# A hybrid decoder layer on one Trainium2 chip: from feature-major to token-major tiles

**Profiler page.** How to read it: one execution, slowest core, us unless ns; L and a number is a source line. 1 busy time by engine, 2 the same in 40 slices (tenths; PEclk the granted TensorE clock), 3 DMA queues, 4 the chain that set the end, 5 groups by cost and what they waited for, 6 DMA issues and landing times.

```text
span 1137.2 us, 21286 instructions; the slowest of 8 cores (1134.1 to 1137.2 us)
## 1 busy us (share of the span) xinstructions
PE 981.6 (86%) x5049; PEld 447.7 (39%) x5142; DVE 566.2 (50%) x879; ACT 449.2 (40%) x823; POOL 74.3 (7%) x79
## 2 busy tenths in 40 slices
PE   2269878889999988996999999987999999997872
PEld 0025444535454533342444444432444444433331
DVE  4287668662333311577766402318666404136765
ACT  3245555578878778465100001123000101035443
POOL 1020000000000000000000111110000111100000
PEclk9999999999999988996999999997999999998996
DMA  9826233200202150014356699992556899980223
GB/s 221 195 23 50 22 30 30 37 5 3 39 4 38 54 134 1 2 18 58 49 78 77 78 147 145 144 149 28 75 75 75 97 146 144 142 122 1 75 75 148
DMA packets 119354, 86.23 MB, mean 76 GB/s; under 512 B 21384, under 2 KB 109704, under 8 KB 118456
## 3 DMA queue, kind: packets, MB, share of 16 engines
q0 software_dynamic: 109232, 61.35, 45.2%
q1 hardware_dynamic: 10000, 23.52, 6.5%
HBM read 137.72 MB, written 8.49 MB: 129 GB/s over the span
## 4 chain that ended last, share of the span: by engine, by line
PE 71%; DVE 13%; issue 7%; ACT 4%; SPq 3%; DMA 2%; DVEq 0%; ACTq 0%
PE ps L388 71%; DVE X L406 4%; DVE hT L406 4%; SPq L450 3%; DVE ZO L406 3%; ACT RS L397 2%; DMA X<-maskS 2%; DVE RE L406 1%; DVE RO L406 1%; DVE RS L406 1%; ACT L397 1%; ACT DT L397 0%; ACT SQ L397 0%; ACT ZO L397 0%; ACT PT L397 0%
## 5 line engine op out<-in xcount | busy, mean ns | idle before, releaser
L388 PE MATMUL ps<-X,WS 128*128 128x512 bf16 x1594 | 386.7, 385 | 21.0 <-DVE X L406 11.0
L388 PE MATMUL ps<-ZO,WS 128*128 128x512 bf16 x1379 | 318.5, 380 | 1.5
L388 PEld LDWEIGHTS ps<-X,WS 128*128 128x128 bf16 x1632 | 159.1, 99 | 212.9 <-issue 48.3
L397 ACT ACTIVATE PT<-ps 128x512 bf16<-128x512 f32 (+3 forms) x382 | 185.7, 548 | 46.4 <-PE ps L388 40.7
L388 PEld LDWEIGHTS ps<-ZO,WS 128*128 128x128 bf16 x1408 | 138.0, 98 | 161.7 <-issue 2.4
L397 ACT ACTIVATE SQ<-ps 128x512 bf16<-128x512 f32 x64 | 37.9, 597 | 288.4 <-PE ps L388 155.2
L406 DVE COPY X<-ps 128x512 f32<-128x512 f32 x40 | 27.7, 691 | 190.7 <-PE ps L388 190.7
L388 PE MATMUL ps<-SQ,ONESB 128*128 128x512 bf16 x159 | 71.4, 462 | 55.8 <-ACT SQ L397 49.4
L435 POOL DMA_DIRECT2D WS<-w_ff x48 | 50.6, 1054 | 647.4 <-PE ps L388 647.4
L388 PE MATMUL ps<-PT,ZO 128*128 128x512 bf16 (+3 forms) x216 | 65.8, 340 | 10.3 <-DVE ZO L406 7.3
L388 PE MATMUL ps<-ZO 128*128 128x256 bf16 (+6 forms) x221 | 68.4, 339 | 1.5 <-ACT PT L397 0.3
(11 more groups left out here) (71 smaller groups left out, 739.3 us busy)
## 6 DMA issues: line engine op xcount, KB each, us to landing
WS<-w_ff POOLq DMA_DIRECT2D x48, 1024.0 KB, 12.0
hT<-xT SPq DMA_DIRECT2D x4, 2048.0 KB, 25.7
yT<-hT SPq DMA_DIRECT2D x3, 2048.0 KB, 6.9
hT<-xT SPq DMA_DIRECT2D x4, 1024.0 KB, 11.9
WS<-w_in POOLq DMA_DIRECT2D x13, 256.0 KB, 8.2
WS<-w_out POOLq DMA_DIRECT2D x2, 1024.0 KB, 11.1
WS<-w_gate POOLq DMA_DIRECT2D x2, 1024.0 KB, 12.1
yT<-hT SPq DMA_DIRECT2D x8, 256.0 KB, 2.3
```

Source lines behind the costliest of these rows:

```text
L388: return pr.add("pe", lambda e: e.matmul(out, lhsT, rhs, start=start, stop=stop, skip_group_check=True), reads, writes, cost=c)
L397: return lambda e: e.activation(out, in_, func, **kw)
```

**Starting point.**

| | before |
|---|---|
| time, median of 3 runs | 1137.93 us (1137.67 to 1138.4) |
| the profiled execution: span of its slowest core | 1137.2 us (cores 1134.1 to 1137.2) |
| TensorE matmul busy | 981.6 us (86%) |
| VectorE busy | 566.2 us (50%) |
| ScalarE busy | 449.2 us (40%) |
| GpSimd busy | 74.3 us (7%) |
| chain that ended last | PE 71%, DVE 13%, issue 7%, ACT 4% |
| HBM read, written | 137.72 MB, 8.49 MB |
| mean granted TensorE clock, share of full | 0.963 to 0.966 |

**Reference program.**

```python
a = rms_norm(x, g_attn_pre)
fq, fk, fv, ff, sq, sk, sv = split(a @ w_in)       # 512,512,512,8,512,128,128 columns
c = cumsum(log_sigmoid(ff + b_forget))             # along the sequence, 8 heads
fox: softmax(fq.fk/8 + c[t] - c[s], causal) @ fv   # 8 heads of 64, all earlier keys
swa: softmax over 128 last keys and a sink, sq.sk/8 + rel_bias, @ sv   # 8 q heads, 2 kv heads
h = x + rms_norm(concat(fox, swa) @ w_out, g_attn_post)
m = rms_norm(h, g_ff_pre)
h = h + rms_norm(square(relu(m @ w_ff1)) @ w_ff2, g_ff_post)
out = h + rms_norm((p @ w_ple) * sigmoid(h @ w_gate), g_ple_post)
```

**Modification.** The kernel is rewritten so that 128 tokens lie on the partitions and the 1024 features along the free dimension wherever a row is normalized. A row sum then comes from one ScalarE activation (Square with an accumulator) over a 128x1024 tile, and Ln and Exp work on 128x1. Where a product needs features on partitions, TensorE transposes eight 128x128 blocks of the normalized tile. Scores of two heads use 64 rows each, in two halves of the array (`64 * hd`), without padded operands; the decay of the keys comes in as the bias of the Exp activation, and blocks off the diagonal get the decay of the queries as a factor behind the product. For P times V the 128x128 block of P is stationary and 65 columns of V and ones move. w_ff2 is loaded once and kept in on-chip memory, w_ff1 is loaded four times (once for each 512 tokens), and the residual stream goes to DRAM and back (`h1D`, `h2D`). Weights come in a host-prepared order with one contiguous run for each partition; the bias and mask of the window come as one tensor. GpSimd may do residual additions, and in the last block it computes the reciprocal root by a power.

The core of the diff:

```diff
+    h1D = dram("h1scr", [S, D], kind="Internal")
+    h2D = dram("h2scr", [S, D], kind="Internal")
...
+        def xload(src, tt, reads=()):
+            i = xh_i[0] % NXH
+            xh_i[0] += 1
+            spdma(XH[i][:, :], src[tt * 128:(tt + 1) * 128, :], list(reads), [("xh", i)], "xh%d" % i)
+            return XH[i], ("xh", i)
...
+        def rstd_act(ss, rs, key):
+            act(rs, ss, AF.Ln, [key, ("c", "eps")], [key], bias=EPSt, scale=1.0 / D)
+            act(rs, rs, AF.Exp, [key], [key], scale=-0.5)
+
+        def transposes(hb, hkey, dst, dkeys, prefer="any"):
+            b = genbank()
+            pb = PSB[:, b * 1024:(b + 1) * 1024].rearrange("p (k t) -> p k t", k=8)
+
+            def fn(e):
+                r = None
+                for k in range(8):
+                    r = e.transpose(pb[:, k, :], hb[:, k * 128:(k + 1) * 128], IDB)
+                return r
+            pr.add("pe", fn, [hkey, ("c", "id")], [("ps", b)], cost=8 * 62.0)
+            evac([("ps", b)], dkeys, dst, pb, prefer=prefer)
...
+        def prenorm(x, xkey, gslot):
+            ss, rs, sk = stcol()
+            hb, hkey = hbuf()
+            act(hb[:, :], x, AF.Square, [xkey], [hkey, sk], accum=ss)
+            rstd_act(ss, rs, sk)
+            dve("scalar_tensor_tensor", [xkey, sk, ("gb", gslot)], [hkey], hb[:, :], x, rs, GB[gslot][:, :],
+                ALU.mult, ALU.mult)
+            return hb, hkey
...
+        def swa_block(n):
+            tg = n // 4
+            tiles = ([0] if n > 0 else []) + [1]
+            for ti, tl in enumerate(tiles):
+                kb = n - 1 if tl == 0 else n
+                i = ptbuf()
+                its = []
+                for g in range(2):
+                    its.append((bank(g), IDB, BM[:, tl, g, :], True, False))
+                for g in range(2):
+                    its.append((bank(g).rearrange("p (c t) -> p c t", c=4), KS[64 * g:64 * g + 64, kb * 128:(kb + 1) * 128],
+                                QS[64 * g:64 * g + 64, tg % 2, :, (n % 4) * 128:(n % 4 + 1) * 128], False, True))
+                mms(its, [("c", "id"), ("BM",), ("KS", kb // 4)] + [("QS", tg % 2, c) for c in range(4)],
+                    [("ps", 0), ("ps", 1)], cost=3 * 219.0 + 60.0)
+                act(PT[i][:, :, :], PS[:, 0:1024].rearrange("p (a x) -> p a x", a=2), AF.Exp, [("ps", 0), ("ps", 1)],
+                    [("pt", i, 0), ("pt", i, 1)])
+                for g in range(2):
+                    mms([(OB[:, g, c, :], PT[i][:, g, c * 128:(c + 1) * 128], VS[:, kb, g, 0:65], ti == 0 and c == 0,
+                          ti == len(tiles) - 1 and c == 3) for c in range(4)],
+                        [("pt", i, g), ("VS", kb), ("VS1",)], [("ps", 4 + g)])
...
+        for st in range(20):
+            if st < 16:
+                x, xkey = xt[st]
+                hb, hkey = prenorm(x[:, :], xkey, 0)
+                transposes(hb, hkey, aT[:, :, st * 128:(st + 1) * 128], [("a", st)])
+                if st + NXH < 16:
+                    xt[st + NXH] = xload(xD, st + NXH)
+            if 0 < st <= 16:
+                v_proj(st - 1)
+            if st > 0 and st % 4 == 0:
+                tg = st // 4 - 1
+                proj(KS[:, tg * 512:(tg + 1) * 512], lambda k: wsk[:, k, :], wbk, tg, ("KS", tg), None)
+                for c in range(4):
+                    proj(QS[:, tg % 2, c, :], lambda k, c=c: wqv[:, k, c, :], wqk, tg, ("QS", tg % 2, c), 0.125)
+            if st == 4:
+                ws0 = qk_load(0)
+            if st == 16:
+                cts = ctables()
+                items0 = qk_proj_items(0, ws0)
+            if st >= 16:
+                items0.pop(0)()
+                cts.pop(0)()
+                items0.pop(0)()
+            if pend is not None:
+                pend()
+                pend = None
+            if st >= 4:
+                pend = swa_block(st - 4)
...
+        def fox_step(p, tg, j, base, first, last):
+            buf = p % 2
+            qT, kT = QK[buf]
+            r0 = j - 4 * tg
+            c0 = 128 * r0 if r0 > 0 else 0
+            N = 512 - c0
+            sb0 = 2 * (s_i[0] % 2)
+            s_i[0] += 1
+            i = ptbuf()
+            diag = r0 >= 0
+            its = []
+            for hd in range(2):
+                its.append((bank(sb0 + hd, N), kT[64 * hd:64 * hd + 64, j * 128:(j + 1) * 128],
+                            qT[64 * hd:64 * hd + 64, tg * 512 + c0:(tg + 1) * 512], True, not diag))
+            reads = [("QK", buf, 0, tg), ("QK", buf, 1, j // 4)]
+            if diag:
+                for hd in range(2):
+                    its.append((bank(sb0 + hd, N), SEL[64 * hd:64 * hd + 64, p, :],
+                                AUG[64 * hd:64 * hd + 64, tg * 512 + c0:(tg + 1) * 512], False, True))
+                for (mk, mq) in MKQ:
+                    for hd in range(2):
+                        its.append((bank(sb0 + hd, 128), mk[64 * hd:64 * hd + 64, :], mq[64 * hd:64 * hd + 64, :], False, True))
+                reads += [("c", "sel"), ("AUG", tg // 2)]
+            mms(its, reads, [("ps", sb0), ("ps", sb0 + 1)], cost=(2 * mmc(N) + 2 * mmc(128) if diag else mmc(N)) + 60.0)
+            for hd in range(2):
+                act(PT[i][:, hd, 0:N], bank(sb0 + hd, N), AF.Exp, [("ps", sb0 + hd), ("CB", tg)], [("pt", i, hd)],
+                    bias=CB[:, tg, j, 2 * p + hd:2 * p + hd + 1])
+            rs = list(range(max(r0, 0), 4))
+            for hd in range(2):
+                mms([(OB[:, hd, r, :], PT[i][:, hd, r * 128 - c0:(r + 1) * 128 - c0], VF[:, j, 2 * p + hd, 0:65],
+                      first and r == 0, last and r == 3) for r in rs],
+                    [("pt", i, hd), ("VF", j), ("VF1",)], [("ps", 4 + hd)])
...
+        def attention(p, fill, every):
+            cnt = 0
             for tg in range(4):
...
+                for j in range(nj):
+                    fox_step(p, tg, j, 0, j == 0 or j == 4 * tg, j == 4 * tg - 1 or j == nj - 1)
+                    if j == 4 * tg - 1:
+                        fox_off_done(p, tg)
+                    if j == 1 and opend:
+                        opend.pop(0)()
+                    cnt += 1
+                    if fill.get(tg) and cnt % every[tg] == 0:
+                        fill[tg].pop(0)()
+                opend.append(fox_done(p, tg))
+                for f in fill.get(tg, ()):
+                    f()
...
+        def resid_out(pb, gslot, x, xkey, tmpi):
+            ss, rs, sk = stcol()
+            hb, hkey = hbuf()
+            ps = PS[:, pb * 512:pb * 512 + 1024]
+            act(hb[:, :], ps, AF.Square, [("ps", pb), ("ps", pb + 1)], [hkey, sk], accum=ss)
+            rstd_act(ss, rs, sk)
+            t = TMP[tmpi]
+            dve("scalar_tensor_tensor", [("ps", pb), ("ps", pb + 1), sk, ("gb", gslot)], [("tmp", tmpi)], t[:, :], ps, rs,
+                GB[gslot][:, :], ALU.mult, ALU.mult)
+            pr.add("dve", dve_fn("tensor_tensor", x, x, t[:, :], ALU.add), [xkey, ("tmp", tmpi)], [xkey],
+                   cost=130 + 1.04 * 1024, alt=("pool", dve_fn("tensor_tensor", x, x, t[:, :], ALU.add), 2500.0))
...
+        def out_tile(tt, pb):
+            x, xkey = xload(xD, tt)
+            for c in range(8):
+                for hh in range(2):
+                    wt, wk = wo[hh]
+                    mm(bank(pb + hh), OT[:, c, tt * 128:(tt + 1) * 128], wt[:, c, :], c == 0, c == 7,
+                       [wk, ("OT", c, tt)], [("ps", pb + hh)])
+            if pb != 6:
+                flush_t()
+            ti = tmp_i[0] % 2
+            tmp_i[0] += 1
+            resid_out(pb, 1, x[:, :], xkey, ti)
+            flush_t()
+            spdma(h1D[tt * 128:(tt + 1) * 128, :], x[:, :], [xkey], [("h1", tt)], "h1_%d" % (tt % 4))
+            hb, hkey = prenorm(x[:, :], xkey, 0)
+            tpend.append(lambda: transposes(hb, hkey, OT[:, :, tt * 128:(tt + 1) * 128], [("OT", c, tt) for c in range(8)]))
...
+        for p in range(4):
+            if p < 3:
+                ws_next = qk_load(p + 1)
+                items = qk_proj_items(p + 1, ws_next)
+                attention(p, {0: items[0:1], 1: items[1:3], 2: items[3:5], 3: items[5:8]}, {0: 3, 1: 4, 2: 5, 3: 5})
+                if p == 2:
+                    pr.retire("A")
+                    for _ in range(4):
+                        w2load()
+                    pr.retire("B")
+                    for _ in range(3):
+                        w2load()
+            else:
+                for hh in range(2):
...
+                fl = {1: [lambda: out_tile(0, 6)], 2: [lambda: out_tile(1, 6), lambda: out_tile(2, 6)],
+                      3: [lambda: out_tile(3, 6), lambda: out_tile(4, 6), lambda: out_tile(5, 6)]}
+                attention(p, fl, {0: 1, 1: 6, 2: 5, 3: 5})
+        GEN[:] = [6, 7]
+        for tt in range(6, 16):
+            if tt == 7:
+                opend.pop(0)()
+            out_tile(tt, [0, 2, 4][tt % 3])
+        pr.retire("P")
+        w2load()
+        pr.retire("C")
```

(231 more changed lines are left out.)

936 lines of the change are left out of this document (299 added, 637 removed).

**Outcome.** New time over old: 0.8916, so faster.

The changed kernel takes 1014.31 us (median; 1013.47 to 1017.27) against 1138.16 us of the kernel before beside it: a ratio of 0.8916, 95% interval 0.8903 to 0.8929, 124 us less.

What follows compares the result with a forecast made beforehand. The prediction took TensorE to bound the kernel: 865 us of estimated TensorE time after the removed and added work, plus 100 us of idle time including lost clock, gave 965 us, range 905 to 1,045 us.

Steps and rivals of the forecast that it cites:

- matmuls by ones: Row sums of the kernel before: removing 160 TensorE matmuls at 0.22 us each was to save 35 us.
- fewer waits the larger gain: Between stages: 128-token tiles let normalization overlap matmuls, cutting the old kernel's 226 us of waits and lost clock; 100 us left.
- The paired scores: Attention scores: two 64-row halves running side by side were to remove about half of the score columns, 40 us.
- The transposes: Added TensorE work on normalized tiles: some 530 transposes at 0.05 us each, 28 us.
- the 865 us of TensorE work: Whole new kernel: estimated TensorE time after removing matmuls by ones and score columns and adding transposes.
- 100 us for idle time and lost clock together: Whole kernel: 30 us at the start, 35 in forgetting attention, 10 before the feed-forward, 25 in the rest and lost clock.
- 911 us: Kernel before: TensorE time summed by the loops, about 4,220 units of 512 columns.
- 165, 210, 42, 465 and 83 us: Forecast by stage: to the window's end, forgetting attention, output, feed-forward and gate, together 965 us.
- a gain of 35 us: Feed-forward: already packed, 187 of 200 us busy, it was to gain some 35 us of its 495.
- The 0.60 us for an exponential: Forgetting attention: ScalarE becomes the limit, two exponentials of 0.60 us a step against about 0.65 us of scores and values.
- The strongest way to slower: 160 attention steps serialize at 2.4 us instead of 1.3, +175 us, plus 60 us of clock: 1,200 us; slower had chance 0.07.

**Why the prediction was right, and 49 us too low.**

The forecast was 965 us in a range of 905 to 1,045 us, faster with a chance of 0.92. The kernel takes 1014.3 us: the direction held and the time lies in the range, but the gain of 173 us was put 49 us too high.

**The main cause of the gain is the row sum.** In the kernel before it sums over partitions: ScalarE squares, TensorE multiplies by ones, ScalarE takes the root of a full tile, and the next stage waits for that. With the row sums taken out, the kernel before falls from 1138 to 1015 us; with them taken out of the new kernel, that one falls from 1014 to 977 us. So the row sums cost 123 us in the old layout and 37 us in the new one, and 86 of the 124 us are that difference. The matmuls by ones are the small part: with one instead of eight for each sum the old kernel gained 16 us. The other 107 us go with squares, roots, the waits at the ends of stages and the clock that falls in them. The clock is about 20 us of the 123 (an estimate from the traces: TensorE's busy time in stretches at 1.2 GHz, halved, is 26 us in the old kernel and 5 us without its row sums); the rest the runs don't part. The forecast had this mechanism: it gave 35 us to the matmuls by ones and called fewer waits the larger gain. Between the two feed-forward halves (760 to 800 us) the granted clock was 0.79, of levels of 1.2 and 2.4 GHz, and TensorE was busy for 29 of 40 us; without row sums it was 1.00 and 40 of 40 at the same place in the program (690 to 730 us). "TensorE: Matmul & The Clock Gate" (Part 1) of the Trainium skill says that the slow clock is the default state and that activity releases it; the trace agrees here: from 514 to 531 us TensorE had only single matmuls by ones with pauses between, and the granted clock of the 20 us from 520 was 0.62.

**The paired scores are the second part.** I had put them at 40 us. With both heads on the same 64 rows the new kernel took 1089.7 us, 75 us more: 52 us are columns by their sum (0.39 us for two matmuls in the two halves, 0.60 us in one), and in the attention the granted clock fell from 0.97 to 0.82 with TensorE listed as busy. Why it falls there, no run shows. The 75 us are what the pairing is worth inside the new kernel and not the distance to the old scores: the new kernel has a product for the decay on the diagonal that the old one held in its augmented operands. "TensorEngine Tiling (Array Packing)" (Key Properties) of the Trainium skill says that different tiles of the array can run their weight loads and matmuls in parallel; the 0.39 us agree.

**The transposes are the price.** I had put about 530 of them at 28 us. Without 224 of them the new kernel took 1000.7 us, 13.7 us less; by that rate 528 cost about 32 us (an estimate from this run). The three parts give 86 + 75 - 32 = 129 us against 124 us measured. That they meet so closely is in part luck: they were taken one by one, the 75 us are no distance to the old kernel, and the rewriting holds other changes too (w_ff2 kept on the chip, the residual stream through DRAM, P as the stationary operand), which were not tried alone.

**The step that failed** is the 865 us of TensorE work. Idle time was right in total (1015.7 - 913.8 = 102 us, where I had left 100 us for idle time and lost clock together), but TensorE was busy for 914 us, 49 us more. About 24 of them are lost clock (an estimate as above, from the trace of the new kernel): it lengthens busy time, not idle time, and came on top of both terms. The old kernel lost about as much, 26 us; the new one without its row sums lost 6.5 us. The other 25 us are busy time at full clock beyond the columns that I had added up; what fills it, no run shows, but the sum was short in the same way for the old kernel (911 us, where 981.6 us busy less 26 us are 956 us).

By stage the forecast was 165, 210, 42, 465 and 83 us; measured are 178.8 us to the first exponential of the forgetting heads, 228.5 us of attention, 41.7 us to the first feed-forward product, 473.4 us of feed-forward and 93.4 us. The attention is 18.5 us longer than forecast: the row sums of the output tiles that are filled into it took 20.7 us of ScalarE, which the exponentials need. With row sums out the attention took 208.6 us, which is the 210 us of the forecast, its granted clock was 0.99 instead of 0.92 (the run doesn't part the two), and the kernel took 977 us at a clock of 0.984 to 0.992 on its cores. I had counted what the row sums leave on TensorE and not what they put on ScalarE. They explain most of the end too (85.5 us without them) but not the 14 us at the start (180.1 us without them), whose cause stays open. The feed-forward holds a wait of 10.5 us that is told below. For it I had taken 495 us and a gain of 35 us, which is not the 465 us of the sum; before the change it took 478.7 us. The 0.60 us for an exponential came out by luck: it is how long one took before (603 ns), when one followed the other after 0.53 us (152.9 us by 286); now it is 0.61 us.

**The strongest way to slower did not come.** I had feared that the 160 attention steps run scores, exponentials and values one after the other. They overlap: ten exponentials run in 6.02 us without a gap while TensorE does scores, values and the next pair's projections:

```profile
248.57 6.02 ACT L355 ACTIVATE RP<-ps,CB 128x512 bf16<-128x512 f32 x10 [0.63 <-PE ps L329]
254.97 1.27 ACT L355 ACTIVATE RP<-ps,CB 128x512 bf16<-128x512 f32 x2 [0.38 <-PE ps L329]
```

**One wait that I had not seen** is late in the output projection: one 512 KB tile of x needs 15.2 us to land from 449.95 us, where 3.9 us is the median, while two tiles of weights of 1 MB are loaded too; whether these slow it, no run shows. TensorE stands for 10.5 us until that tile is normalized, and the clock of the 20 us from 460 is 0.53 (a piece of the chain that ended last, with start and us; then a stretch with us, busy us and instructions of PE, PEld, DVE, ACT and POOL, granted clock, DMA share and GB/s):

```profile
449.95 15.20 DMA XH<-x
```

```profile
460.00:480.00 20.00, 10.08 (x38) 4.43 (x39) 5.74 (x6) 6.34 (x12) 0.00 (x0) 0.53 0.84 231
```

**What to carry to other kernels.**

The price of a reduction over partitions by a matmul with ones was here for the most part not its matmuls (16 of 123 us) but the chain that it makes at the end of each stage, and the clock that TensorE loses in it: take the reduction out of a copy of the kernel before you size it, and take out its matmuls alone to see how much of it is that. When a reduction moves to another engine, look at what that engine does in the same stretch: beside exponentials it is not free. Lost clock belongs in a sum as a term of its own, since it lengthens busy time, not idle time. And check a sum of columns against the busy time of the kernel that you have, before you use it for the next one: here it was short by about 45 us before and 25 us after.

**What had not been expected of the hardware.**

With the score pairs on one half of the array the granted clock fell to 0.57 in the 20 us from 200 us and to 0.54 in those from 260 us, with TensorE listed as busy for 19.6 and 18.6 of 20 us; just before, in the 20 us from 180 us, it was busy for 18.0 us at 0.84. These are means of stretches at 1.2 and at 2.4 GHz. In the new kernel the same loop with the pairs on both halves had 0.97 from 180 to 300 us, and the feed-forward block, with 128-row matmuls back to back, had 1.00 from 600 to 800 us. The stretches with the pairs on one half (us, busy us and instructions of PE, PEld, DVE, ACT and POOL, granted clock, DMA share, GB/s):

```profile
180.00:200.00 20.00, 18.00 (x138) 8.87 (x140) 5.52 (x12) 10.79 (x18) 0.53 (x1) 0.84 0.29 53
200.00:220.00 20.00, 19.56 (x117) 9.58 (x118) 4.11 (x7) 8.97 (x17) 0.00 (x0) 0.57 0.00 1
260.00:280.00 20.00, 18.61 (x113) 9.11 (x115) 4.10 (x7) 10.63 (x20) 0.00 (x0) 0.54 0.01 2
```
